# Transformer block with attention and 32 experts: ScalarE's order, where small loads are issued, and the order of the gates and the out-projection

### What does this kernel compute?

```
proj = rms_norm(x) @ w_in            # 1024 x 6400: diff q,k,v | swa q,k,v | gates
ya = diff_attention(qa, ka, va)      # 8 heads, two softmax maps a head, dense chunk-causal
yb = swa_attention(qb, kb, vb)       # 16 query heads on 2 kv heads, window, sinks
mix = sigmoid(g0) * ya + sigmoid(g1) * yb
x = x + mix @ w_out
x = x + moe_ffn(rms_norm(x))         # 32 experts, top 4 of them a token, SwiGLU
```

### Which lines change?

The order of the last gate chunks is changed: 0 now follows 2, and the narrow chunk 3 is last. The mixture is handled in three groups of blocks for each token tile. The out products run column half by column half. ScalarE's whole split in even slots becomes one half in every slot, at the slot's end, three half chunks ahead. SP issues loads that POOL and ACT issued. The bias line's product moves from TensorE's head to the end of unit 1, on another bank. POOL builds its constants before its first wait. Renumbered semaphore values that follow from this are left out below.

More of the change, by code:

```diff
@@ L499, in _ @@
             nc.gpsimd.memset(sel_pair[:, PAIRS:PAIRS + 1], 0.0).then_inc(consts, 1)
+            for t in range(TT):
+                pool.wait_ge(xsq, t + 1)
+                link(nc.gpsimd.tensor_scalar(ssx[:, t:t + 1], ssx[:, t:t + 1], 1.0 / D, EPS, ALU.mult, ALU.add))
+                nc.gpsimd.tensor_scalar(epst[:, t:t + 1], ssx[:, t:t + 1], HD * EPS, None, ALU.mult)
+                nc.gpsimd.tensor_tensor(rsx[:, t:t + 1], ssx[:, t:t + 1], nhalf[:, 0:1], ALU.pow).then_inc(xrs, 1)
+                pool.wait_ge(xrs, t + 1)
+                nc.gpsimd.tensor_scalar(hsx[:, t:t + 1], rsx[:, t:t + 1], 0.5, None, ALU.mult).then_inc(xhs, 1)
             def bias_tile(i):
@@ L731, in x1_square @@
                                      accum_out=ssh[:, t, d:d + 1]).then_inc(x1sq, 1)
-            for t in range(TT):
-                for d in range(N_OUT):
+            for d in range(N_OUT):
+                for t in range(TT):
                     x1_square(t, d)
@@ L933, in mix_lo @@
             def mix_lo(n):
-                t, g = (n, 0) if n < TT else (n - TT, 1)
+                t, g = divmod(n, MIX_GROUPS)
+                k0, k1 = MIX_BLOCKS[g][0], MIX_BLOCKS[g][-1] + 1
                 dve.wait_ge(mixT_hi_ready, n + 1)
-                for i in range(2):
-                    k0 = MIX_BLOCKS[g][2 * i]
-                    part = (slice(None), slice(k0, k0 + 2), slice(t * P, (t + 1) * P))
-                    last = nc.vector.tensor_tensor(mixT_lo[part],
-                                                   TR[t][g][:, 2 * i * P:2 * (i + 1) * P].rearrange("p (b s) -> p b s", b=2),
-                                                   mixT_hi[part].bitcast(F), ALU.subtract)
-                last.then_inc(mixT_lo_ready, 1)
+                part = (slice(None), slice(k0, k1), slice(t * P, (t + 1) * P))
+                nc.vector.tensor_tensor(mixT_lo[part], mix_bank(t, g).rearrange("p (b s) -> p b s", b=k1 - k0),
+                                        mixT_hi[part].bitcast(F), ALU.subtract).then_inc(mixT_lo_ready, 1)
             q = 4 * HD
@@ L1231, in mix_transposes @@
             def mix_transposes(n):
-                t, g = (n, 0) if n < TT else (n - TT, 1)
-                pe.wait_ge(mix_ready, 1 if g == 0 else 2 + t)
-                for i in range(4):
-                    kk = MIX_BLOCKS[g][i]
-                    last = nc.tensor.transpose(TR[t][g][:, i * P:(i + 1) * P], gates[:, t, kk * P:(kk + 1) * P], ident[:, :])
+                t, g = divmod(n, MIX_GROUPS)
+                pe.wait_ge(mix_ready, 1 if g < MIX_GROUPS - 1 else 2 + t)
+                dst = mix_bank(t, g)
+                for i, kk in enumerate(MIX_BLOCKS[g]):
+                    last = nc.tensor.transpose(dst[:, i * P:(i + 1) * P], gates[:, t, kk * P:(kk + 1) * P], ident[:, :])
                 last.then_inc(mixT_mm, 1)
@@ L1280, in out_product @@
                         pe.wait_ge(w_lo_ready, 2 * c + kk // 4 + 1)
+                    if kk == 4 and (t, d) == (1, 1):
+                        router(0, 0)
+                        router(0, 1).then_inc(route_mm, 1)
                     last = mm(ps, mixT_hi[:, kk, cols], ring_r[:, dense_buf(c), kk, :], False, kk == KB - 1)
@@ L1295, in router @@
                 return last
[L1297 removed]
+            mix_transposes(MIX_GROUPS - 1)
             out_product(0, 0)
[L1299 to L1301 removed]
+            for g in range(MIX_GROUPS):
+                mix_transposes(MIX_GROUPS + g)
             out_product(1, 0)
[L1303 to L1305 removed]
+            out_product(0, 1, lambda: x1_transpose(0, 0))
             x1_transpose(1, 0)
[L1307 removed]
+            out_product(1, 1, lambda: x1_transpose(0, 1))
+            x1_transpose(1, 1)
             router(1, 0)
[L1309 removed]
             router(1, 1).then_inc(route_mm, 1)
```

79 lines of the change are left out of this document (31 added, 48 removed).

### What does the profiler show before the change?

The page is one execution under the profiler, slowest core; times in us unless marked ns, Lnnn a source line. Parts: engine busy times, 40 slices in busy tenths (PEclk is TensorE's granted clock), DMA queues, the critical chain, the costliest instruction groups (busy, mean ns, idle before and its releaser), DMA issues.

```text
span 1209.0 us, 13836 instructions
## 1 busy us (share of the span) xinstructions
PE 1095.3 (91%) x5185; PEld 535.6 (44%) x5185; DVE 344.6 (29%) x789; ACT 254.4 (21%) x485; POOL 73.8 (6%) x133
## 2 busy tenths in 40 slices
PE   6899997789999898989899899989898989898988
PEld 4678786673443434343434342434342424243433
DVE  4577755641221212121212121212121202020212
ACT  4675755311111101010101010101010111110101
POOL 4532410000000000000000000000000000000000
PEclk9999998889999999999999999999999999999999
DMA  9644433497899999999999999999999999999995
GB/s 304 215 166 166 130 118 137 159 381 313 320 428 427 431 425 432 427 427 431 426 431 427 428 430 427 430 428 428 428 428 429 428 429 428 428 429 429 428 428 224
DMA packets 47073, 442.14 MB, mean 366 GB/s; under 512 B 4540, under 2 KB 5640, under 8 KB 22120
## 3 DMA queue, kind: packets, MB, share of 16 engines
q1 hardware_dynamic: 44720, 436.23, 86.6%
q0 software_dynamic: 1680, 5.39, 1.6%
q10 hardware_dynamic: 648, 0.19, 0.1%
HBM read 440.69 MB, written 1.10 MB: 365 GB/s over the span
## 4 chain that ended last, share of the span: by engine, by line
PE 64%; DMA 25%; ACT 4%; issue 3%; POOL 2%; DVE 2%; SPq 1%; POOLq 0%; DVEq 0%
PE bank L1364 40%; DMA ring<-in_expert_w_gate_up 24%; PE bank L1139 20%; ACT ring_r L585 2%; PE bank L1393 1%; PE bank L1385 1%; PE bank L1144 1%; ACT e L660 1%; SPq L387 1%; DMA kT_b<-in_bucket_one_hot 1%; POOL rs L526 0%; DMA bt<-bias_line 0%; POOL rso L543 0%; POOL ss L525 0%; PE bank L1237 0%
## 5 line engine op out<-in xcount | busy, mean ns | idle before, releaser
L1364 PE MATMUL bank<-ring,r_k 128*64 128x512 f32 x3040 | 692.1, 607 | 71.0 <-DMA ring<-in_expert_w_gate_up 64.0
L1364 PEld LDWEIGHTS bank<-ring,r_k 128*64 128x64 f32 x3040 | 234.8, 139 | 496.1 <-issue 494.1
L1087 DVE TENSOR_TENSOR xres<-xres,bank 128x512 f32<-128x512 f32 x68 | 46.7, 687 | 396.0 <-PE bank L1139 396.0
L1093 DVE TENSOR_SCALAR gates<-bank 128x256 f32<-128x256 f32 x64 | 27.2, 424 | 306.4 <-PE bank L1364 306.4
L1139 PE MATMUL bank<-ring_r,xres_r 128*128 128x512 f32 (+1 forms) x416 | 107.4, 401 | 3.4 <-ACT ring_r L585 2.4
L757 ACT ACTIVATE pT<-bank 128x256 f32<-128x256 f32 x16 | 6.1, 383 | 420.7 <-PE bank L1407 420.7
L1139 PEld LDWEIGHTS bank<-ring_r,xres_r 128*128 128x128 f32 x416 | 77.3, 196 | 19.5 <-issue 3.8
L1139 PEld LDWEIGHTS bank<-pT,yb 128*128 128x128 f32 x544 | 68.6, 201 | 14.0 <-issue 13.0
L1139 PE MATMUL bank<-pT,yb 128*128 128x128 f32 x544 | 73.0, 289 | 1.0 <-DVE pT L1047 1.0
L766 ACT ACTIVATE r_qb<-bank 128x512 f32<-128x512 f32 x32 | 19.1, 597 | 246.0 <-PE bank L1364 246.0
L809 DVE TENSOR_TENSOR ring_r<-ring,ring_r 128x2048 fp32r<-128x2048 f32 (+1 forms) x30 | 66.3, 2215 | 13.9 <-ACT ring_r L585 13.9
(11 more groups left out here) (182 smaller groups left out, 610.3 us busy)
## 6 DMA issues: line engine op xcount, KB each, us to landing
ring<-in_expert_w_gate_up SPq DMA_DIRECT2D x126, 2048.0 KB, 17.1
ring<-in_expert_w_down SPq DMA_DIRECT2D x64, 2048.0 KB, 17.1
ring<-in_w_in SPq DMA_DIRECT2D x11, 2048.0 KB, 8.6
bt<-bias_line POOLq DMA_DIRECT2D x16, 256.0 KB, 3.7
ring<-in_w_out SPq DMA_DIRECT2D x2, 2048.0 KB, 7.7
ring<-in_w_in SPq DMA_DIRECT2D x3, 1024.0 KB, 7.4
r_hq<-in_x SPq DMA_DIRECT2D x2, 512.0 KB, 4.0
xres<-in_x SPq DMA_DIRECT2D x2, 512.0 KB, 3.9
```

The costliest lines, as they stand in the source:

```text
L1087: nc.vector.tensor_tensor(xs, xs, Z[t][:, :], ALU.add).then_inc(scat_read, 1)
L1093: nc.vector.tensor_scalar(gate_c[:, n % 2, :], src[:, 0], LIMIT, None, ALU.min).then_inc(gate_ready, 1)
L1364: last = nc.tensor.matmul(ps[half, :], lhsT[:, k0 + r, half], chunk_row(m + a, r, c0, first), start=opens and r == 0, stop=closes and r == ...
```

### How fast was the old version?

| what | value |
|---|---|
| median of three runs | 1212.52 us |
| the profiled execution, its own time | 1210.73 us |
| its span, first to last instruction | 1209.0 us |
| mean granted TensorE clock | 0.976 |
| PE busy | 1095.3 us (91%) |
| DVE busy | 344.6 us (29%) |
| ACT busy | 254.4 us (21%) |
| POOL busy | 73.8 us (6%) |
| read from HBM | 440.69 MB, 365 GB/s over the span |
| bytes of the SP queue | 436.23 MB |

### What happened to the run time?

New time over old: 0.989, so faster.

The changed kernel takes 1199.55 us (median of four runs, 1199.08 to 1200.48) against 1212.42 us for the kernel before in the same session: ratio 0.989, 95% interval 0.9873 to 0.9907. The forecast was 1199.

The account below looks back on a forecast made before the run. Expert loads bound the kernel, but start with job 0, so TensorE's earlier waits count: 2.7 + 2.4 + 1.2 + 2.7 + 6.9 - 2.2 = 13.7 us off the profiled 1210.7, on the median's scale 1199 us; range 1193 to 1206.

Parts of the forecast that it names:

- The head and slot 1: Kernel start: chunk 0's second half lands earlier, 2.7 us; slot 1: the wait for the first normed q goes, 2.4 us.
- The step on the rule of issuing engines: In the head: by the rule the gain would be 0.6 us; the trace's dip suggested more, so 2.7 was taken.
- the rival of 1201 us: In the head: loads land no earlier because the dip has another cause and stays; head gives 0.6 us; chance 0.12.
- Slots 2 to 4: Early slots: one half split makes ScalarE earlier for the bias rows, sums, root and scale unchanged; 1.2 us gained (0 to 2.2).
- Attention slots: Item slots: exponentials ahead of the split remove TensorE waits of 1.93 and 0.75 us; 2.7 us gained (0 to 3.3).
- the rival in which it becomes the pace: Attention slots: ScalarE's slot grows longer than TensorE's and the kernel gets slower, 1217 us; chance 0.04.
- the cover: Attention slots: ScalarE's work through the half split ends at 7.8 us, within slots of 8.0 to 8.4 us.
- The last gates: From unit 19's end to the last router product: full units 20 and 21 shorten TensorE's waits; 6.9 us gained (2 to 11).
- the chain of copies and half splits: Second out product: ScalarE alternates the second token's copies with chunk 14's half splits; 4.8 us of new wait.
- The clock: TensorE's last units: two clock falls go with the old waits, one new fall is counted, -2.2 us (0 to -5.4).
- The sum: Whole kernel: 13.7 us off the profiled execution of 1210.7 us gives 1197.0, on the median's scale 1198.8, said as 1199.

Follow-up runs that it names:

- the loads alone: Kernel before with only the changed loads, GpSimd's constants and the bias line's product; ScalarE's split order and the last units as before: 1207.37 us.
- the run with the scale ahead: Changed kernel with VectorE's scale of the normed q or k ahead of the half residual in slots 0 to 4: 1201.11 us.

### Why the prediction held and where it did not

**The head and slot 1** (2.7 + 2.4 = 5.1). Shown: 5.5 us at unit 2's second pass, 5.2 in job 0's start with the loads alone. The half chunk landed at 12.5 us. The step on the rule of issuing engines went astray in one point. The Trainium skill ("DMA: Bandwidth & Descriptors", section "Issuing engines are not separate DMA queues") says that loads of different issuers interleave on the same 16 engines and that the choice saves issue time alone. The two runs with early lambda loads agree with it: 1202.7 and 1202.6 us, whoever issued. It did not speak for the rival of 1201 us, as I had it, because the change moved the packets in time, not only from one issuer to another.

**Slots 2 to 4** (1.2). Missed: the changed kernel loses 1.7 us there against before (5.5 us ahead at the second pass of unit 2, 3.8 at that of unit 6). I said that the chain of sums, root and scale is unchanged. With the half split there earlier, VectorE's residual starts right behind the sums and holds GpSimd's first step at 2.2 us; alone on the kernel before, the new order takes 0.8 us off these waits (2.79 for 3.58). The wait of 2.11 us for GpSimd's tile was not in the sum as a growing one, and the clock fell behind it (granted 0.50 at 57 to 59 us), some 1.5 us: with 3.78 us of waits (0.55, 1.12, 2.11) against 3.58 before, that fall is most of the loss.

**Attention slots** (2.7). Shown: both waits go, 2.8 us of lead between the slots before and after them, and both return at 1.94 and 0.76 us when the order is undone. The timeline of one such slot of the changed kernel, VectorE's maxima, then ScalarE's first exponential, half split and next square:

```profile
116.52 0.17 DVE L900 TENSOR_SCALAR nmax<-rmax 128x4 f32<-128x4 f32 x1
...
116.87 0.39 ACT L670 ACTIVATE e<-e,nmax 128x128 f32<-128x128 f32 x1
...
119.13 1.91 ACT L587 ACTIVATE ring_r<-ring 128x2048 fp32r<-128x2048 f32 x1
121.88 0.60 ACT L627 ACTIVATE sq<-bank 128x512 f32<-128x512 f32 x1 [0.84 <-PE bank L1153]
```

ScalarE still waits 0.84 us for TensorE at the end of this slot and 0.17 at the end of the next, so the rival in which it becomes the pace is out; the cover is as thin as was said.

**The last gates** (6.9). This is the step that failed, not in its size but in its cause. It put the waits of 4.96 and 7.56 us down to the short units 20 and 21 and credited the new gate order. The length of the stretch came out: 80.0 us from unit 19's end to the last router product, where the forecast makes 78.0 and 2.2 more for the clock, and so, roughly, did the single waits (2.20 for 1.3, 3.31 for 3.25, 3.7 for 4.8 in the second out product). But the timeline after was built with ScalarE's new order in it, and the difference was booked on the reorder. The earlier trace rows held the cause: VectorE's 5.07 us for ScalarE's split. The runs price the two: the split order takes 12.0 us off job 0's start with the old last part (268.30 to 256.25), 9.8 of them behind the end of unit 19 (94.9 to 85.1 us); the new last part puts 6.4 on (256.25 to 262.66), 5.8 of them behind that end, and 4.7 of these are the chain of copies and half splits that was foreseen as a cost inside a gain. So the length was met by that gain less this loss, and not by a gain of the reorder.

**The clock** (one fall, -2.2). The fall behind the mixture came and cost some 1.5 us, by the two short passes of 2.06 and 1.72 us where 1.19 and 1.12 stand for unit 24. The one in slot 5, of like size, was not forecast. The fall that before had behind the last router products starts earlier: 16 router products of 3.46 us, a gather of 6.74 where 5.79 stood.

**The sum** did not come out on its own scale; that the total was met is luck. The forecast took 13.7 us off the profiled execution, all ahead of job 0. Seen there are 10.8 (5.5 in the head and slot 1, -1.7 in slots 2 to 6, 2.8 in the attention slots, 3.9 instead of 4.7 behind unit 19, and 0.3 between), so the profiled execution was to be 1197.0 us and took 1200.48, and job 0 starts at 262.66 and not near 260. The forecast then added 1.8 us, as the profiled execution of before lay that much below its median; that of the changed kernel lies 0.9 above its own. These 2.7 us of scatter between executions bring 1199 and 1199.55 together.

### What carries over to other kernels?

A sum over a change with several parts prices the whole; which part pays is seen only when each is run alone, and a part that loses can hide in a total that is right. When a wait's releaser itself stood idle, follow its own idle time one step further before naming the cause: the 5.07 us of VectorE stood in the rows. Copies that feed an in-order chain go one slot ahead in small pieces, and not between the pieces of another chain.

### What did the hardware show unexpectedly?

512 packets of four small loads (128 KB in all) took the DMA engines from 385 to 396 GB/s down to 145 to 155 in a window of two microseconds, from either issuer.

A step of GpSimd on 128x8 elements took 0.31 us alone and 2.20 to 2.21 us where VectorE's residual of 2.28 us ran. The Trainium skill ("SBUF — State Buffer", section "Who interferes with whom") says that a VectorE instruction with two SBUF inputs contends with GpSimd's reads, that the ports they share are an exclusive lock, and that the order of issue decides who blocks. The traces agree: in the changed kernel the residual starts at 43.04 us, 0.25 ahead of the step of 2.20; in the run with the scale ahead, where the residual comes later, the same step takes 0.31.

When the clock falls stays open. Behind waits of 2.11 and 2.90 us in slots 3 to 5 it fell, behind 1.33 and 1.68 there it did not; behind 2.01 us ahead of the mixture it fell in one kernel and not in another. In the head the wait of 4.27 us changed nothing: four products took 2.05 us ahead of it and 2.04 behind. With the loads alone four took 1.17 us there, and behind a wait of 1.68 us 2.04, at a granted clock of 0.50 (14 to 16 us).
